# The start of each expert's second product moved into the middle of the next expert's first product, in a mixture-of-experts block

**Trace summary.** The page is one execution under the profiler, slowest core; times in us unless marked ns, Lnnn a source line. Parts: engine busy times, 40 slices in busy tenths (PEclk is TensorE's granted clock), DMA queues, the critical chain, the costliest instruction groups (busy, mean ns, idle before and its releaser), DMA issues.

```text
span 1123.2 us, 12921 instructions
## 1 busy us (share of the span) xinstructions
PE 1039.6 (93%) x5144; PEld 487.1 (43%) x5144; DVE 315.1 (28%) x645; ACT 141.6 (13%) x244; POOL 16.0 (1%) x49
## 2 busy tenths in 40 slices
PE   8999999999999999999989989898989898989896
PEld 5888985443434343434333333333424242424232
DVE  5676533212121212121212121212122121312121
ACT  2266312100000000000000000000000000000000
POOL 1101000000000000000000000000000000000000
PEclk9999999999999999999999999999999999999999
DMA  8705949899969999999999999999999999999995
GB/s 331 268 30 206 334 170 401 363 425 428 428 265 405 430 428 429 427 429 428 429 428 429 428 428 428 428 428 429 428 429 428 429 428 428 428 428 428 429 428 199
DMA packets 45899, 432.24 MB, mean 385 GB/s; under 512 B 5137, under 2 KB 14386, under 8 KB 21042
## 3 DMA queue, kind: packets, MB, share of 16 engines
q1 hardware_dynamic: 45874, 431.90, 92.2%
HBM read 430.83 MB, written 1.05 MB: 385 GB/s over the span
## 4 chain that ended last, share of the span: by engine, by line
PE 56%; DMA 38%; SPq 1%; ACT 1%; DVE 1%; issue 1%; POOL 0%; ACTq 0%; DVEq 0%
DMA W<-in_expert_w 38%; PE bank L991 18%; PE bank L1017 14%; PE bank L736 8%; PE bank L955 5%; PE bank L888 2%; PE bank L1049 2%; PE bank L766 1%; ACT W1B L656 1%; SPq L336 1%; PE bank L712 1%; PE bank L777 1%; PE bank L786 1%; PE bank L865 1%; PE bank L999 1%
## 5 line engine op out<-in xcount | busy, mean ns | idle before, releaser
L1017 PE MATMUL bank<-W,W1B 128*64 128x512 f32 x1008 | 227.6, 600 | 32.4 <-ACT W1B L656 28.6
L991 PE MATMUL bank<-W1B,HT 128*64 128x512 f32 x1024 | 227.3, 595 | 20.9 <-DMA W1B<-in_expert_w 20.9
L991 PE MATMUL bank<-W,HT 128*64 128x512 f32 x1024 | 225.5, 595 | 5.0 <-DMA W<-in_expert_w 5.0
L1408 DVE TENSOR_SCALAR HT<-bank 128x512 f32<-128x512 f32 x32 | 22.1, 692 | 446.8 <-PE bank L991 446.8
L1017 PEld LDWEIGHTS bank<-W,W1B 128*64 128x64 f32 x1008 | 71.0, 137 | 171.4 <-issue 157.0
L991 PEld LDWEIGHTS bank<-W1B,HT 128*64 128x64 f32 x1024 | 72.2, 137 | 167.5 <-issue 143.2
L991 PEld LDWEIGHTS bank<-W,HT 128*64 128x64 f32 x1024 | 71.2, 137 | 151.0 <-issue 137.2
L651 ACT ACTIVATE YB<-HT 128x512 f32<-128x512 f32 x32 | 20.2, 631 | 569.0 <-DVE HT L1408 569.0
L1049 PE MATMUL bank<-OT,YB 128*128 128x512 f32 x128 | 58.7, 601 | 13.3 <-DVE OT L1427 13.3
L1427 DVE COPY OT<-bank 64x512 f32<-64x512 f32 x32 | 21.9, 683 | 171.1 <-PE bank L1017 171.1
L955 PEld LDWEIGHTS bank<-W1B,H 128*128 128x128 f32 x480 | 54.7, 192 | 12.2 <-issue 12.2
(11 more groups left out here) (211 smaller groups left out, 725.1 us busy)
## 6 DMA issues: line engine op xcount, KB each, us to landing
W<-in_expert_w SPq DMA_DIRECT2D x127, 2048.0 KB, 24.3
W1B<-in_expert_w SPq DMA_DIRECT2D x62, 2048.0 KB, 31.2
W<-in_w_in SPq DMA_DIRECT2D x8, 1024.0 KB, 11.9
W<-in_w_in SPq DMA_DIRECT2D x2, 2048.0 KB, 17.3
W1B<-in_expert_w SPq DMA_DIRECT2D x4, 1024.0 KB, 8.4
W<-in_w_o SPq DMA_DIRECT2D x2, 2048.0 KB, 12.6
W1B<-in_w_in SPq DMA_DIRECT2D x1, 2048.0 KB, 25.1
HELD_W<-in_expert_w SPq DMA_DIRECT2D x1, 2048.0 KB, 13.9
```

Source lines behind the costliest of these rows:

```text
L991: last = pe.matmul(dst[g * CH:(g + 1) * CH, :], xT[:, k, a * CH:(a + 1) * CH], w1_of[a][:, k, at:at + 512], start=False, stop=True, skip_g ...
L1017: last = pe.matmul(YP[i * CH:(i + 1) * CH, :], actT[:, q, g * CH:(g + 1) * CH], src[:, k, 512 * i:512 * i + 512], start=False, stop=True, ...
L1408: dve.tensor_scalar(gate_sb, GATE[:, :], LIMIT, None, ALU.min).then_inc(gate_ready, 1)
```

**Old kernel.**

- time, median of three (lowest to highest): 1126.38 us (1125.88 to 1127.73)
- profiled execution: time / span: 1125.07 / 1123.2 us
- PE (TensorE matmul) busy: 1039.6 us (93%)
- DVE, ACT busy: 315.1 (28%), 141.6 us (13%)
- read from memory: 430.83 MB, 385 GB/s over the span
- the same, each stretch of about 59 us from 400 to 1048 us: 428 to 429 GB/s
- PE idle at L1017 before the W2 matmuls, released by ACT L656: 28.6 us in all
- PE idle at L991 before the W1 matmuls, released by weight loads: 20.9 us (W1B) and 5.0 us (W)

**Task.**

```python
logits = (hf @ router_w + router_b)
top_v, top_i = lax.top_k(logits, TOP_K)            # 4 of 32
top_w = jax.nn.softmax(top_v, axis=-1)
# for each expert e and its tokens xb
hm = xb @ w1[e] + b1[e]                            # w1[e]: 1024 x 2048
gate, up = hm[:, :D_FF], hm[:, D_FF:]
gate = jnp.minimum(gate, SWIGLU_LIMIT)
up = jnp.clip(up, -SWIGLU_LIMIT, SWIGLU_LIMIT)
glu = gate * jax.nn.sigmoid(SWIGLU_ALPHA * gate)
y = ((up + 1.0) * glu) @ w2[e] + b2[e]             # w2[e]: 1024 x 1024
# x + sum over the token's experts of top_w * y
```

**Change tried.**

`expert_y` is split. Its beginning (the four transposes of the activation, the bias matmul into YP, and for the second expert of a pair the transposes of `pick_w`) becomes `begin_y`, and TensorE runs it between tiles 3 and 4 of the following `gate_up`. For the very last expert, which has no following `gate_up`, it stays where it was. ScalarE's program is reordered to fit: the copy of the transposed activation comes ahead of the next sigmoid, and the copy to `comb` ahead of it too. No instruction, tile or load is added or taken away.

```diff
@@ ScalarE
-            def expert_out(e, a):
+            def act_out(e):
 
                 act.wait_ge(act_tr, e + 1)
                 act.activation(actT, ATP[:, :].rearrange("p (j s) -> p j s", s=P), ACT.Copy).then_inc(actT_ready, 1)
 
+            def y_out(e, a):
+
                 act.wait_ge(w2_used, e * KT + 2 * KT)
                 act.activation(y_sb[a * CH:(a + 1) * CH, 1, :], YP[CH:P, :], ACT.Copy).then_inc(y_high, 1)
 
             def two_experts(j, c, last):
                 pair = j + PAIRS * c
+                act_out(pair * 2)
                 sigmoid(pair * 2 + 1)
-                expert_out(pair * 2, 0)
+                y_out(pair * 2, 0)
+                act_out(pair * 2 + 1)
+
+                act.wait_ge(pickw_tr, pair + 1)
+                act.activation(comb, CTP[:, 0:SEQ].rearrange("p (t s) -> p t s", s=P), ACT.Copy).then_inc(comb_ready, 1)
                 if not last:
                     sigmoid(pair * 2 + 2)
-
-                act.wait_ge(pickw_tr, pair + 1)
-                act.activation(comb, CTP[:, 0:SEQ].rearrange("p (t s) -> p t s", s=P), ACT.Copy).then_inc(comb_ready, 1)
-                expert_out(pair * 2 + 1, 1)
+                y_out(pair * 2 + 1, 1)
@@ TensorE
-            def gate_up(pair, a, biased=False):
+            def gate_up(pair, a, biased=False, between=None):
...
                 for k in range(KT):
+                    if k == KT // 2 and between is not None:
+                        between()
                     if a == 0 and k % (KT // 2) == 0:
...
-            def expert_y(pair, a):
+            def begin_y(pair, a):
 
                 e = pair * 2 + a
+                if a == 0:
+                    pe.wait_ge(added, pair * 4 + 4)
                 pe.wait_ge(act_ready, e + 1)
                 for q in range(4):
                     last = pe.transpose(ATP[:, q * P:(q + 1) * P], up_sb[:, q * P:(q + 1) * P], ident[:, :])
                 last.then_inc(act_tr, 1)
-                first = isinstance(pair, int) and pair == 0
                 if a == 1:
-
+                    pe.wait_ge(pickw_ready, pair + 1)
+                    for t in range(TT):
+                        last = pe.transpose(CTP[:, t * P:(t + 1) * P], pick_w[:, t, :], ident[:, :])
+                    last.then_inc(pickw_tr, 1)
                     pe.wait_ge(y_low, e)
                     pe.wait_ge(y_high, e)
                 pe.matmul(YP[:, :], sel[a].bitcast(part32), b2_parts.bitcast(part32), start=True, stop=True)
+
+            def expert_y(pair, a):
+
+                e = pair * 2 + a
+                first = isinstance(pair, int) and pair == 0
                 pe.wait_ge(actT_ready, e + 1)
                 for k in range(KT):
...
                 pe.wait_ge(up_ready, pair * 2 + 1)
-                gate_up(pair, 1)
+                gate_up(pair, 1, between=lambda: begin_y(pair, 0))
                 if not last:
 
                     gather(pair + 2)
 
-                pe.wait_ge(added, pair * 4 + 4)
                 expert_y(pair, 0)
                 if not last:
 
                     pe.wait_ge(up_ready, pair * 2 + 2)
-                    gate_up(pair + 1, 0)
-
-                pe.wait_ge(pickw_ready, pair + 1)
-                for t in range(TT):
-                    ins = pe.transpose(CTP[:, t * P:(t + 1) * P], pick_w[:, t, :], ident[:, :])
-                ins.then_inc(pickw_tr, 1)
+                    gate_up(pair + 1, 0, between=lambda: begin_y(pair, 1))
+                else:
+                    begin_y(pair, 1)
                 expert_y(pair, 1)
```

**Outcome.** Run time stayed within half a per cent, down by 0.33%.

The changed kernel takes 1122.73 us (1121.47 to 1122.98, nine executions) against 1125.97 us (1125.58 to 1127.73, nine executions beside it). The ratio is 0.9967, 95% interval 0.9957 to 0.9977: faster by 0.33%, or 3.7 us with an interval of 2.6 to 4.8 us. The profiled execution took 1122.92 us with a span of 1120.9 us.

A forecast was written before the change was run, and what follows sets the result against it. Weight loads were taken to bind from about 350 us on, so only less idle DMA time counts: 3.7 (first gap) + 0.5 (dip) + 0.9 (end) = 5.1 us, giving 1121.3 us, range 1119.5 to 1123.6.

The forecast's parts named there:

- Most of the 28.6 us of waits on the copy buys nothing: From about 350 us on: weight loads bind at 428 GB/s, so removing waits on the copy only lengthens waits for weights.
- The first gap closes 3.7 us earlier: Traffic gap at about 311 to 321 us: ends at expert 3's first W2 half, behind four copy waits totalling 3.7 us.
- No new wait takes the place of the removed ones: Mid gate_up: moved transposes need an activation ready some 3 us after its gate_up; at least 7 us have passed.
- The feared delay of the W1 buffers' release: Second half of gate_up: release about 1.5 us later per expert; 16 late loads give about 1128 us; chance of slower 0.03.
- The dip in the traffic at 350 us: Traffic dip at about 350 us: waits on the next expert's W2 and shrinks by that expert's own 0.5 us.
- The end gives up to 0.9 us: Experts 30 and 31: expert 30's first W2 half starts 0.9 us earlier, expert 31's first W2 load is issued that much sooner.

**Why the prediction was right, and which of its terms were too large.**

**The main cause, shown.** The kernel gains 3.7 us (2.6 to 4.8) because a gap in the weight traffic at about 311 to 321 us becomes 3.4 us shorter (10.9 to 7.5 us of idle traffic). The gap lasts until the first half of expert 3's W2 has been used, as only then the next load in the sync engine's order, expert 4's W2, has a free buffer: it was issued at 319.10 us before and at 316.16 us after. TensorE alone decides that moment, and four waits for the copy of the transposed activation, of experts 0 to 3, used to lie ahead of it. The change in the first two pairs alone gained 3.0 us (1.7 to 4.3). The change in the other 14 pairs alone gained nothing (ratio 1.0001, 0.9992 to 1.0011). And 3.5 us of transposes added in those first two pairs took the whole gain away (ratio to the kernel before 1.0011, 1.0002 to 1.0020). The order of the loads has a part in the gap that was not tested: expert 6's W1, whose buffer TensorE had left by 313.0 us, waited behind expert 4's W2 until 323.28 us in the kernel before.

**Most of the 28.6 us of waits on the copy buys nothing, as the loads bind.** Right. Of the 29.9 us of waits on the copy that the wait view gives, 25.4 us came back as waits for weights (29.2 to 54.6 us), and TensorE was busy for 2.6 us more. With 20.9 us of transposes added to experts 6 to 29 the ratio to the kernel before was 0.9976 (0.9966 to 0.9985) instead of 0.9967 (0.9957 to 0.9977): 1.0 us of 20.9, within the intervals, and about 2.5 us at most. From 360 to 1080 us the traffic was 428 to 429 GB/s, whatever TensorE did. The Trainium skill, DMA: Bandwidth & Descriptors, section "Where 436 GB/s comes from", puts the ceiling of the ports into SBUF at 435 GB/s and says that for loads from HBM the limit of about 358 GB/s per core binds. With one core running, the trace is 1.5% below the first and 20% above the second: here the measured rate decides, and the 358 GB/s did not bind.

**The first gap closes 3.7 us earlier, the sum of the four idle times 0.45 + 1.31 + 0.53 + 1.39.** Right in mechanism, a little too large: 3.29 us (97.80 to 94.51 us from expert 1's W1 to expert 3's W2). The missing 0.4 us belongs to the even experts. There the waits were 0.45 and 0.53 us, but from the start of gate_up to the W2 matmuls 18.84 us became 18.64 us for expert 0 and 18.93 us became 18.62 us for expert 2: 0.2 and 0.3 us. The rest went to TensorE itself: gate_up and the gather together took 17.55 us in one piece and 17.81 us with the block between the halves. For the odd experts, which have no gather in between, the same reckoning gives 1.33 and 1.41 us gained against waits of 1.31 and 1.39 us, so nothing was lost there. A reason that fits the rows, though no run tests it alone: with an even expert's block moved, TensorE changes between weights of 64 and of 128 columns four times instead of twice, with an odd one's twice as before. From start to start, in the changed kernel, 32 matmuls of W1 take 7.02 us where matmuls with 128 columns follow and 6.92 us where W2's follow, and the gather takes 3.77 us ahead of W2's instead of the 3.67 us it took ahead of the transposes. Of each odd expert's wait 0.86 us came from the copy's place behind the sigmoid and the copy to comb; with ScalarE's order alone 1.31 and 1.39 us fell to 0.45 and 0.53 us.

**No new wait takes the place of the removed ones.** Right: no W2 matmul waits for ScalarE in the changed kernel, and the moved block starts without a wait for even and odd experts. The feared delay of the W1 buffers' release cost nothing that a run shows, though it is there (expert 4's four W1 loads were issued over 11.82 us instead of 10.63 us); the change in the last 14 pairs alone, which has it 27 times, took 1.0001 of the time before.

**The dip in the traffic at 350 us gives 0.5 us.** Too large: 1.8 to 1.6 us of idle traffic, 0.2 us. The wait of 0.53 us ahead of it was an even expert's, of which less is gained, as said above.

**The end gives up to 0.9 us.** The step that failed. The start of expert 30's first W2 half did move up to its landing, from 4.04 to 4.77 us ahead of the start of the second half, and expert 31's first W2 load was so issued 0.7 us earlier, near the 0.9 us reckoned. But the second half's start came 12.76 us after expert 30's last landing instead of 13.24 us: 0.5 us in that pair of traces. Other traces with the new end show 13.7, 12.3 and 12.3 us, one with the old end 13.3 us and one with ScalarE's new order alone 12.7 us. So the gain at the end is about 0.5 us and less than the scatter. No run isolates it; the change in the last 14 pairs alone has this end and the dip, and leaves at most 0.9 us for both.

**The sum.** 3.3 + 0.2 + 0.5 = 4.0 us from the traces against 5.1 us predicted and 3.7 us (2.6 to 4.8) measured. The forecast of 1121.3 us missed 1122.73 us by 1.4 us, inside its range of 1119.5 to 1123.6 us. The three terms were read off as whole idle times, and each came out smaller. That the sum of the traces meets the measured gain is in part luck, as the interval is 2.2 us wide.

**What stays open.** Whether a shorter gap comes back microsecond for microsecond is shown to about 1 us only:

| kernel | less idle traffic in the gap | gained (interval) |
|---|---|---|
| the full change | 3.4 us | 3.7 us (2.6 to 4.8) |
| the change in the first two pairs | 3.4 us | 3.0 us (1.7 to 4.3) |
| the full change, transposes added to experts 6 to 29 | 3.4 us | 2.7 us (1.7 to 3.8) |
| ScalarE's order alone, two timings | 1.8, 1.7 us | 0.7 us (-0.5 to 1.8), 0.7 us (-0.3 to 1.6) |
| the change in the other 14 pairs | 0.5 us | -0.1 us (-1.2 to 0.9) |
| the full change, transposes added to experts 0 to 3 | 0.5 us | -1.2 us (-2.3 to -0.2) |

The gap is read from one trace each. All but the first kernel gained less than their gap became shorter, and for the last the interval excludes the 0.5 us; what cost it the rest is not known. ScalarE's order alone may be worth 1.6 us or nothing. The moved transposes with ScalarE's old order were not run, so how the gain divides between the two parts of the change is open as well.

**What to carry to other kernels.**

Where loads saturate the memory path, count only the idle time of the traffic: find its gaps, read which use of a buffer ends each, and follow the chain of the engine ahead of that use. Here the first 4 of 31 such waits made the gain, and with the other 27 removed alone nothing was gained. Where an idle time is removed by splitting a matmul stream, take the cost of the split off it (here 0.2 to 0.3 us where it added changes between weights of 64 and of 128 columns, and nothing where it added none). And before moving an instruction on one engine, look at the program order of the engine that is waited for: most of the longer wait was the copy's place behind a sigmoid and another copy.

**What the runs showed of the hardware.**

The pace of the saturated loads was not quite the same in every trace. From the start of expert 3's W2 matmuls to the landing of expert 30's last W2 half, all traffic but the dip, it took 1097.01 - 315.41 = 781.6 us before, 1095.04 - 312.52 = 782.5 us after, and 782.3 to 783.8 us in the runs with the change in the first pairs, in the later pairs, with the work added late, with it added early, and with ScalarE's order alone. Each is one execution of another kernel, so what part of the spread is the kernel's is not shown; nine executions of the kernel before spread by 2.2 us as well (1125.58 to 1127.73 us). That spread of 2 us is more than half of the 3.7 us to be measured. In the two profiled executions 0.9 us of it stands against the change, whose span fell by only 2.3 us, and single traces cannot weigh terms of half a microsecond at the end.
